# A decoder layer on one core: counts placed singly, merge weights rounded two units ahead, last rows normalized on VectorE

### What is the reference?

```python
SEQ, D_MODEL, D_FF, TOPK, WINDOW = 2048, 1024, 3072, 256, 128   # float32, one layer

def reference(x, ...):
    x = layer_norm(ALPHA * x + token_mixer(x, ...), ln1_g, ln1_b)
    return layer_norm(ALPHA * x + conv_ffn(x, ...), ln2_g, ln2_b)

def token_mixer(x, ...):
    z = x @ w_in
    ...
    # A: for each query the 256 best keys by score = sum_h wi_h * relu(qi_h . ki), then attention on them
    # B: sliding-window attention (128) with sinks
    ya, yb = sparse_attention(...), sliding_window_attention(...)
    g = sigmoid(gate)
    merged = g[..., :D_MODEL] * (ya @ w_pa) + g[..., D_MODEL:] * (yb @ w_pb)
    return merged @ w_o

def conv_ffn(x, ...):
    c = causal_depthwise_conv3(x @ w_up) + conv_b
    return (gelu(c[..., :D_FF]) * c[..., D_FF:]) @ w_down
```

### What was edited?

It has three parts. In the front stage's plan a turn is given 11.5 us in place of 12.9, and each of ScalarE's five counts has an entry of its own, 1.75 us apart, so that evictions and roundings can be ordered between them. In the merge, ScalarE and VectorE round the weights of unit u + 2 (and ScalarE applies the sigmoid to that unit's gates) before the work of unit u, in place of unit u + 1; the number of buffers stays three. The stores of a quarter's normalized rows and the reloads of the residual rows move in SyncE's queue into units 0 and 2 of the next quarter. In the last four row blocks, ScalarE's scaling and GpSimd's addition are gone: VectorE normalizes each block with two operations before it turns to the next one.

```diff
@@ stage_front, plan
         for t in range(TURNS):
-            at.append((start + 12.9 * t, ("turn", t, 0)))
-        over = start + 12.9 * TURNS
+            at.append((start + 11.5 * t, ("turn", t, 0)))
+            for i in range(NA):
+                at.append((start + 11.5 * t + 0.3 + 1.75 * i, ("count", t, ND + i)))
+        over = start + 11.5 * TURNS
@@ stage_front, ScalarE
-                elif op == "turn":
+                elif op == "count":
+                    w = (blocks[k] + 1) * P
                     act.wait_ge(S["dv"], dv_cand + PER * j)
-                    for i in range(ND, M):
...
@@ stage_tail, SyncE
             for q in range(NQ):
                 for m in range(KT):
                     u = KT * q + m
+                    if q and m == 0:
+                        store_mid(q - 1, 0)
+                        store_mid(q - 1, 1)
                     if u + R < NU:
                         load_unit(u + R)
+                    if q and m == 0:
+                        store_mid(q - 1, 2)
+                        store_mid(q - 1, 3)
+                    if q and m == 2:
+                        for t in range(TB):
+                            sp.wait_ge(st[t], 16 * q)
+                            load_res(TB * q + t)
+                        if q == 1:
+                            load_x(0)
...
                 if q + 1 < NQ:
                     load_y(q + 1)
-                    for t in range(TB):
-                        store_mid(q, t)
-                    for t in range(TB):
-                        sp.wait_ge(st[t], 16 * (q + 1))
-                        load_res(TB * (q + 1) + t)
-                    if q == 0:
-                        load_x(0)
@@ stage_tail, ScalarE
             weights(0)
+            weights(1)
             for q in range(NQ):
                 for m in range(KT):
                     u = KT * q + m
-                    if u + 1 < NU:
-                        weights(u + 1)
+                    if u + 2 < NU:
+                        weights(u + 2)
...
-            for b in range(TB):
-                o = acc[(NH - 1) % 2][:, b, :]
-                act.wait_ge(S["nmd"], b + 1)
-                act.activation(o, o, ACT.Identity, scale=rstd2[:, b:b + 1], bias=nmr[:, b:b + 1]).then_inc(S["an"], 1)
@@ stage_tail, VectorE
-                    if m and u + 1 < NU:
-                        weights(u + 1)
+                    if (m or q == 0) and u + 2 < NU:
+                        weights(u + 2)
...
-                if q + 1 < NQ:
-                    weights(KT * (q + 1) + 1)
-                else:
+                if q + 1 == NQ:
                     low_up(0)
...
                 moments1(q, 2)
                 moments1(q, 3)
-                if q + 1 == NQ:
+                if q + 1 < NQ:
+                    weights(KT * (q + 1) + 2)
+                else:
                     low_up(1)
...
-            add_last(0)
-            for b in range(1, TB):
-                shift_last(b - 1)
+            for b in range(TB):
                 add_last(b)
-                gain_last(b - 1)
-            shift_last(TB - 1)
-            gain_last(TB - 1)
-            dve.wait_ge(S["gm"], TB)
-            o = acc[(NH - 1) % 2][:, TB - 1, :]
-            dve.tensor_tensor(o, o, gb2[:, 1, :], ALU.add).then_inc(S["ofd"], 1)
+                o = acc[(NH - 1) % 2][:, b, :]
+                link(dve.scalar_tensor_tensor(o, o, mv2[:, b, 0:1], gb2[:, 0, :], ALU.subtract, ALU.mult))
+                dve.wait_ge(S["pw2"], (NH - 1) * TB + b + 1)
+                dve.scalar_tensor_tensor(o, o, rstd2[:, b:b + 1], gb2[:, 1, :], ALU.mult, ALU.add).then_inc(S["od2"], 1)
@@ stage_tail, GpSimd
-                if v > NB - TB:
-                    o = acc[(NH - 1) % 2][:, t - 1, :]
-                    pool.wait_ge(S["gm"], t)
-                    pool.tensor_tensor(o, o, gb2[:, 1, :], ALU.add).then_inc(S["ofp"], 1)
```

More of the change, by code:

```diff
@@ L378, in _ @@
                     act.activation(out[:, j % RO, :], acc[:, j % 4, :], ACT.Copy).then_inc(S["ev"], 1)
-                elif op == "turn":
+                elif op == "count":
+                    w = (blocks[k] + 1) * P
                     act.wait_ge(S["dv"], dv_cand + PER * j)
-                    for i in range(ND, M):
[L382 to L387, removed]
+                    if counts >= 2:
+                        act.wait_ge(S["ac"], counts - 1)
+                    act.activation(junk[:, counts % 2, 0:w], scores(k), ACT.Sign, scale=-1.0, bias=cand[:, k:k + 1].bitcast(F32),
+                                   accum_out=cnt[:, k:k + 1]).then_inc(S["ac"], 1)
+                    counts += 1
         @block.vector
@@ L1144, in stage_tail @@
         mhalf = s.sb("mhalf", [P, 1], F32)
-        nmr = s.sb("nmr", [P, TB], F32)
         spots = ExitStack()
@@ L1179, in stage_tail @@
                  "tr", "xhd", "xld", "cl", "gb2", "ul0", "ul1", "uhd", "uld", "dl0", "dl1", "dhd", "dsd", "um", "cs", "cv",
-                 "ge", "hm", "hr", "hs", "dm", "da", "ms2", "pw2", "od2", "so0", "so1", "nmd", "an", "gm", "ofp", "ofd")
+                 "ge", "hm", "hr", "hs", "dm", "da", "ms2", "pw2", "od2", "so0", "so1")
         S = {n: s.sem(n) for n in names}
@@ L1317, in _ @@
                 r0 = (NH - 1) * TH + b * P
-                if b + 1 < TB:
-                    sp.wait_ge(S["ofp"], b + 1)
-                else:
-                    sp.wait_ge(S["ofd"], 1)
+                sp.wait_ge(S["od2"], (NH - 1) * TB + b + 1)
                 sp.dma_start(out[r0:r0 + P, :], acc[(NH - 1) % 2][:, b, :]).then_inc(S[f"so{(NH - 1) % 2}"], 16)
@@ L1534, in add_last @@
                 spread_of(acc[(NH - 1) % 2][:, b, :], stat2, mv2, b, "ms2")
[L1536 to L1543, removed]
             dve.memset(mhalf[:], -0.5).then_inc(S["mhd"], 1)
```

### What did one profiled run look like?

How to read it: one execution, slowest core, us unless ns; L and a number is a source line. 1 busy time by engine, 2 the same in 40 slices (tenths; PEclk the granted TensorE clock), 3 DMA queues, 4 the chain that set the end, 5 groups by cost and what they waited for, 6 DMA issues and landing times.

```text
span 3623.6 us, 40448 instructions
## 1 busy us (share of the span) xinstructions
PE 3391.3 (94%) x15020; PEld 2697.7 (74%) x15064; DVE 2506.4 (69%) x4097; ACT 1661.5 (46%) x2030; POOL 677.7 (19%) x370
## 2 busy tenths in 40 slices
PE   7999999968888999969899999999999999999997
PEld 5788778855556666647777888888888888888886
DVE  5899999987776766536555765567566766576566
ACT  5767888126566666663222333333333333333332
POOL 1012132334455656650000000000000000000001
PEclk9999999979999999989999999999999999999998
DMA  6322233352211120027554432223332332223230
GB/s 168 50 90 94 93 105 103 117 158 72 52 51 40 43 59 24 17 66 213 174 163 117 151 128 93 92 83 128 122 105 93 108 128 92 97 102 112 92 105 32
DMA packets 232927, 356.36 MB, mean 98 GB/s; under 512 B 43421, under 2 KB 150573, under 8 KB 218782
## 3 DMA queue, kind: packets, MB, share of 16 engines
q1 hardware_dynamic: 231678, 349.42, 31.2%
q0 software_dynamic: 1056, 4.36, 0.3%
HBM read 289.60 MB, written 64.13 MB: 98 GB/s over the span
## 4 chain that ended last, share of the span: by engine, by line
PE 50%; DVE 2%; ACT 1%; DMA 1%; issue 1%; POOL 0%; SPq 0%; DVEq 0%
PE tl_ps L88 17%; PE tl_ps L89 17%; PE tl_ps L90 17%; DMA tl_pr<-in_w_pb_dram 0%; DVE tl_stat L1449 0%; PE tl_ps L1643 0%; DVE tl_sg L1439 0%; ACT tl_ph L1330 0%; DMA tl_yr<-yt 0%; DVE tl_xr L1459 0%; DVE tl_xr L1466 0%; DVE tl_nmr L1538 0%; ACT tl_woh L1350 0%; ACT tl_sg L1332 0%; DVE tl_xr L1467 0%
## 5 line engine op out<-in xcount | busy, mean ns | idle before, releaser
L90 PE MATMUL tl_ps<-tl_xh,tl_ul 128*128 128x512 f32 x1536 | 597.5, 389 | 0.0
L88 PE MATMUL tl_ps<-tl_xh,tl_uh 128*128 128x512 f32 x1536 | 597.5, 389 | 0.0
L89 PE MATMUL tl_ps<-tl_xl,tl_uh 128*128 128x512 f32 x1536 | 597.5, 389 | 0.0
L1378 ACT ACTIVATE tl_c<-tl_ps,tl_cb,tl_cw 128x512 f32<-128x512 f32 x192 | 148.8, 777 | 748.5 <-PE tl_ps L90 748.5
L789 POOL TENSOR_TENSOR plo<-pf,phi 128x1024 fp32r<-128x1024 f32 x168 | 415.7, 2476 | 345.1 <-ACT phi L838 344.9
L88 PE MATMUL frt_acc<-frt_xh,frt_wh 128*128 128x512 f32 x864 | 339.2, 393 | 18.7 <-issue 8.7
L89 PE MATMUL frt_acc<-frt_xl,frt_wh 128*128 128x512 f32 x864 | 338.1, 391 | 0.0
L90 PE MATMUL frt_acc<-frt_xh,frt_wl 128*128 128x512 f32 x864 | 337.8, 391 | 0.0
L88 PEld LDWEIGHTS tl_ps<-tl_xh,tl_uh 128*128 128x128 f32 x1536 | 288.3, 188 | 60.0
L90 PEld LDWEIGHTS tl_ps<-tl_xh,tl_ul 128*128 128x128 f32 x1536 | 288.3, 188 | 59.9
L89 PEld LDWEIGHTS tl_ps<-tl_xl,tl_uh 128*128 128x128 f32 x1536 | 288.3, 188 | 59.6
(11 more groups left out here) (270 smaller groups left out, 7460.1 us busy)
## 6 DMA issues: line engine op xcount, KB each, us to landing
tl_ur<-in_w_up_dram SPq DMA_DIRECT2D x96, 1024.0 KB, 4.8
tl_dr<-in_w_down_dram SPq DMA_DIRECT2D x64, 768.0 KB, 4.4
zt<-frt_out SPq DMA_DIRECT2D x108, 256.0 KB, 4.6
frt_wr<-in_w_main_dram SPq DMA_DIRECT2D x51, 512.0 KB, 4.2
att_raw<-zt SPq DMA_DIRECT2D x64, 256.0 KB, 4.1
tl_sg<-zt SPq DMA_DIRECT2D x64, 256.0 KB, 4.5
frt_xr<-in_xt_dram SPq DMA_DIRECT2D x12, 1024.0 KB, 7.5
yt<-y SPq DMA_DIRECT2D x32, 256.0 KB, 2.3
```

The lines of the kernel that those rows point to most:

```text
L88: pe.matmul(out, ahi, bhi, start=first, stop=False)
L89: pe.matmul(out, ahi, blo, start=False, stop=False)
L90: return pe.matmul(out, alo, bhi, start=False, stop=last)
L1378: act.activation(c[:, k % 2, a, :], up(k, a), ACT.Identity, scale=cw[:, 2, a, k % NS:k % NS + 1], bias=cb[:, a, k % NS:k % NS + 1]).then_i ...
```

### How fast was the old version?

| what | value |
|---|---|
| time of the profiled execution | 3625.67 us |
| span of its profile | 3623.6 us |
| TensorE matmul busy | 3391.3 us (94%) |
| VectorE busy | 2506.4 us (69%) |
| ScalarE busy | 1661.5 us (46%) |
| GpSimd busy | 677.7 us (19%) |

### Did it help?

New time over old: 1.0057, so slower.

The changed kernel took 3648.41 us (median of 6 runs, 3644.39 to 3657.13) beside 3629.47 us for the kernel before: a ratio of 1.0057, with a 95% interval of 1.0047 to 1.0067. One execution of the kernel before, at 3897.19 us, was 7% slower than the others and does not enter the ratio. The change makes the kernel slower by about 19 us, and 3649 us was forecast. The parts of that sum are another matter.

A forecast was written before the change was run, and what follows sets the result against it. The prediction took three stretches to set the end, with the first merge quarter's chain running through ScalarE and VectorE, not TensorE. It summed 3630 + 25 + 5 - 6 - 5 = 3649 us, range 3615 to 3678.

The forecast's parts named there:

- Quarter 0: First quarter of the merge: a wait for a fresh gate transfer enters each turn, seven units costing about 25 us.
- the loop: Merge, one turn per unit: landing 5.0, sigmoid 0.96, roundings 0.96 and 1.1, gating 1.3 and 0.7; some 10.3 us, was 6.7.
- Quarters 1 to 3: Later merge quarters: same loop better hidden, stores leave the path, low-part waits shrink at borders, grow inside; about +5 us.
- The growth inside: Merge quarters 1 to 3: waits for low parts grow inside the quarters; no separate size, within the +5 us.
- The search: VectorE's 14.4 us of waits for ScalarE's counts mostly go, but held-back evictions leave 6 us gained.
- The fear about shorter turns: Search: a plan shorter than the real turns holds back evictions; no separate size, within the 6 us gained.
- The end: Last row blocks: the small shift of 2.30 us per block goes, about 5 us gained.
- the shift: Last row blocks: a small operation of 2.30 us per block, a hop to ScalarE and back, that goes.

### Why was the prediction right, and which terms were off?

The kernel is slower because of the merge, and the main cause is that ScalarE and VectorE round weights, and ScalarE takes the gates' sigmoid, two units ahead with buffers for three. Working two units ahead with three buffers makes ScalarE ask for transfers that could not have been issued earlier, because their buffer has only just become free. With the roundings alone put back to one unit ahead, the stretch from the first merge product to the up projection fell from 434.6 to 392.6 us, its length before (392.8), and the kernel took 3610.55 us in place of 3648.41.

Point by point:

- *Quarter 0: a fresh gate transfer enters the loop, some 10.3 us per unit in place of 6.7, about 25 us.* Right in mechanism and size: 9.7 to 10.3 us a unit and 25.7 us in all. (The terms listed for the loop add up to 10.0 us, not 10.3; seven units at 10.0 would have made 23 us.) One thing was missing: behind the gates stand the weights. With only the sigmoid put back to one unit ahead, quarter 0, from its first merge product to the first product with `w_o`, took 67.1 us, between the 54.8 of the kernel before and the 80.5 of the changed one. The weights' issue is behind the gates' in SyncE's queue, so their transfer then took the place in the loop, 7.52 us to landing.
- *Quarters 1 to 3: about +5 us, since stores leave the path and the loop is hidden better.* Right in sign, too small: +16.1 us. The prediction gave no working for the 5 us. The gain expected from taking the stores off the path did not come: with the stores and reloads moved and the roundings one unit ahead this stretch took 337.9 us, beside 338.0 in the kernel before. The growth inside was mis-sized: the loop was priced with the gates alone, and here the weights decide. With the sigmoid alone put back to one unit ahead the stretch stayed at 354.0 us. Behind the gates and the moved reloads a weight transfer landed 12.93 us after its issue in quarter 1, 9.13 and 8.36 in the next two, and one gated sum of each quarter came 12.6 to 19.0 us after the one before it, where the longest such step had been 8.6 to 14.2. How much of this the moved reloads add to the rounding order was not separated.
- *The search: 6 us gained of 14.4, the plan's shorter turns holding back evictions.* Too small: the front became 15.5 us shorter. The mechanism was another: the prediction took the gain from VectorE's waits for counts. Those hardly moved (14.4 to 11.2 us in the search); the search became 41 us shorter because VectorE's small operations between the turns seldom ran into GpSimd's subtractions any more (busy 78.0 us before, 38.9 after). Of the 41 us the front gave only 15.5, since TensorE's products then ended it: the last store of the masks that the search yields moved from 776.4 to 732.4 us, the last product from 770.6 only to 761.7. The fear about shorter turns was sound for another kernel: with the planned length alone changed and the counts in one block, the kernel took 3652.92 us, 22 us more than before; TensorE waited 32 us for low parts of weights and for evictions in its front, where it had waited 10. With the counts in single places the same planned length worked; single places with the old length were not run.
- *The end: about 5 us gained.* 4.3 us measured, so the size was right. Why the shift was long the prediction did not say: it took 0.16 us where GpSimd was idle and 2.29 to 2.32 beside GpSimd's addition, which the change removes as well. Each block still waits for GpSimd's power, 1.53 us beside VectorE's first pass over the block.

That the sum came out within a microsecond was luck: two mis-sized terms, 11 us too little cost in the later quarters and 9.5 us too little gain in the front, cancelled. That the kernel would be a little slower, and from a fresh transfer in quarter 0's loop, was not luck. With the whole merge part undone and the other two kept, the kernel took 3604.64 us, so the change contains a gain of 26 us under a cost of some 40 to 44.

The Trainium skill, page "DMA: Bandwidth & Descriptors", section "Rules for kernel authors", advises to issue a transfer early and wait on its semaphore late. The traces agree: with the gates asked for one unit ahead ScalarE waited 2.2 us for them in all, and with two units ahead 57.3, since an earlier wait without a further buffer does not move the issue.

### What carries over to other kernels?

How far ahead a stage may work is set by its buffers: with three, asking for unit u + 2 before unit u's work means asking for what unit u - 1 has just released, so list for every look-ahead which instruction frees the buffer and what lies between it and the request. Where one engine issues all transfers in order, look also at what stands ahead of the request, since a wait ahead of it passes on. When one engine stretches another's operations, moving the cause by a microsecond or two in a third engine's order can be worth more than the waits listed for it: here the search became 41 us shorter, where VectorE's listed waits for counts were 14.4 us. What the whole kernel keeps of that depends on what ends the stage then, here 15.5 us.

### What did the runs show of the hardware?

- A VectorE operation of 14 columns with two tiles as inputs took 2.26 us in place of 0.17 when GpSimd's subtraction of two tiles (2.40 us) had just begun, and up to 4.4 us when a 4.5 us one had. VectorE's counts, which read one tile each, were not stretched: in the kernel before those of 640 columns took 0.88 us both in the 10 turns in which a subtraction was running and in the 21 in which none was. One tile as input is no protection by itself: a tensor-scalar operation of 14 columns just ahead of the search took 2.29 us in place of 0.18, 0.14 us after a subtraction had begun. The Trainium skill, page "SBUF — State Buffer", section "Who interferes with whom", says that a VectorE instruction with two SBUF inputs contends with a GpSimd instruction that reads SBUF, and that one with at most one SBUF input does not, outside the modes in which VectorE uses two ports. The two-input rows and the counts agree; whether the tensor-scalar operation ran in such a mode no trace here shows.
- Such time is counted as busy, not as waiting: 49 of the 78.0 us (78.0 less 31 times 0.93, the five operations undisturbed) stand in no list of waits, and the prediction sized the search from that list.
- The same front code ended between 762.0 and 772.1 us in the four kernels that contain it. In the order of their fronts (762.0, 766.2, 768.2 and 772.1 us) TensorE waited 0, 1.8, 4.0 and 6.1 us for a low part made by GpSimd. Why that wait differs was not found, and each front is one execution, where executions of one such kernel lie 7 to 14 us apart; differences of a few us between these kernels' totals are to be read stretch by stretch.
